# Where the rows of a cached page lie in SBUF: one key in each of 128 partitions, or eight keys in each of 16

## The chip, the cores and the metric

The kernel runs on one core of one Trainium2 chip. The metric is the device time of one launch in microseconds, as the median of several runs. A profiled execution of the kernel before serves to read where the time goes.

## What is computed

One step of a decoder of two layers for two groups of requests that share the weights: a prompt of 512 new tokens, and eight samples ("requests") with four new tokens each and 1024 cached tokens. Each layer runs a matrix memory (mLSTM) beside a sparse attention, merges both, and ends with a feed-forward part. The change is in the attention of the samples. Their cache lies in pages of 128 tokens, eight pages for a sample, wherever the page table says:

```python
ki_past = cache_kidx[l, page_table].reshape(B, past, IDX_DIM)          # 64 floats for a token
scores = einsum('bth,bths->bts', w, relu(einsum('bthd,bsd->bths', qi, ki_all)))
idx, valid = top 256 keys by score, of those not later than the query
kg, vg = cache_k[l, phys, off], cache_v[l, phys, off] of those keys     # 4 heads of 64 floats for a token
p = softmax(where(valid, q . kg, -inf));  o = p @ vg
```

The kernel attends to all 1056 keys and adds a mask of 0 or -1e30 in place of a gather.

## The kernel before, in words

Everything is float32. The weights come in slabs through a ring of two buffers; large products are split in a high and a low part and run as three products on TensorE (PE). The program is written for five engines by hand: what stands in `sync_layer`, `pool_layer`, `act_layer`, `tensor_layer` and `vector_layer` runs on SP, POOL, ACT, PE and DVE in that order, with semaphores between them, and the loop over the two layers has all engines meet at its end. Both layers run the same instructions.

Cached pages are read in three places of a layer; each page is one DMA whose source row is read from the page table first (`page`, `value_load`).

- **Index keys.** `load_index_keys(b)` on SP loads sample b's eight pages (32 KB each) into `ki_pages`, two samples deep; the load of b waits until PE has turned sample b-2 (`s_kiturn`). PE turns one page after the other (`turn_index_keys`, line 1324 in `tensor_layer`), 128 keys on the partitions becoming 128 columns, and `index_dots` multiplies with the index queries. After a ReLU, `relu_s` holds 1056 columns for each sample in the order of the keys, a matmul with `wS` (line 1379) sums the heads, and DVE picks the 256 largest by 32 rounds of `pick_sample` and makes the mask `pen_s`.
- **Keys.** `load_keys(b)` on SP (line 587) loads sample b's eight pages of 128 KB into the 2048 columns of `K_PLACE[b]`. Samples 0, 1 and 6 come early (and sample 7 from POOL); samples 2 to 5 come after the state stores have landed (`s_stored`), 4 and 5 into a piece of `proj` that is free only once the prompt's heads are turned (`s_a_turned`). PE takes the samples by twos: `turn_keys(i, hf)` (line 1574) waits for `k_in` of both samples and turns 64 blocks of 128x128 altogether, `sample_logits` (line 1584) multiplies with the queries, `finish_logits` (line 1596) adds the mask through a matmul with `rep`.
- **Values.** `load_values(b)` on POOL (line 764, sample 1 on SP) loads into `V_PLACE[b]`; `sample_values` (line 1615) multiplies the turned probabilities with one page after the other. POOL loads sample 7's keys (line 771), then values 2 and 3, 4 and 5 (after PE has turned the first pair's keys of sample 0 and 1), and 6 and 7 (after PE has turned samples up to 5).

Before, a page lands with one token in each partition: page g of sample b fills columns 256 g to 256 g + 255 of all 128 partitions.

```python
sp.dma_start(k_pages(b)[:, g, :], A["cache_k"][page(b * PAGES + g), :, :].rearrange("a p d -> p (a d)")).then_inc(k_in[b], 16)
```

Of the kernel before, what the change touches and what calls it, by code (L numbers as in the profile page):

```python
# [21 lines left out]
P = 128  # L22
# [4 lines left out]
NS = DB * DT  # L27
# [3 lines left out]
PAGE = 128  # L31
PAGES = 8
PAST = PAGE * PAGES
CONV_ROW = 568
POOL = DB * PAGES * 5 // 4
MH = 4
KVH, QH, IH, HD = 4, 8, 8, 64
DFF = 2816
# [30 lines left out]
ROWS_AT, FOLD_AT = 4, (None, 1, 1, 1, 6)  # L69
SMALL = [(0, 64, IK), (64, 68, MI), (68, 76, IK + 64), (76, 96, 0), (96, 100, MI + MH)]  # L70
ROW_KEY, ROW_IN, ROW_W, ROW_FORGET, NSMALL = 0, 64, 68, 96, 100
# [3 lines left out]
def slots_before(i):  # L75
# [7 lines left out]
CONST = [("ident", P), ("ones", P), ("cos", 160), ("sin", 160), ("bcm", NS), ("blk", DB), ("rep", 2 * P),  # L83
         ("sel", MH * P), ("newpen", NS), ("pen0", P)]
CAT = {}
# [6 lines left out]
def build(nc, A, O):  # L92
    ctx = ExitStack()
    with ctx:
# [32 lines left out]
        s_kipage_in0 = sem("kipage_in0")  # L127
        s_kipage_in1 = sem("kipage_in1")
# [147 lines left out]
        tails = sb("tails", 8 * 27)  # L276
        negM = sb("negM", T, MH)
        gcols = sb("gcols", 64)
# [19 lines left out]
        def ps(bank, n=1):  # L298
            return psum[:, 512 * bank:512 * (bank + n)]

        def const(name, rows=P):
            a, n = CAT[name]
            return con[0:rows, a:a + n]
# [9 lines left out]
        x_spill = nc.dram_tensor("x_spill", (P, KT * T), F32).ap()  # L313
        negM_rows = nc.dram_tensor("negM_rows", (MH, SEQ), F32).ap()

        def conv_place(m):
            return (x, 2048 + CONV_ROW * m) if m < MH else (qk2, 2048 + CONV_ROW * (m - MH))

# [12 lines left out]
        va = proj[:, 7440:8720].rearrange("p (t c) -> p t c", t=5)  # L331
        mv = proj[:, 8720:11300].rearrange("p (t h c) -> p t h c", t=5, h=MH)
        mo = proj[:, 11300:13860].rearrange("p (t c) -> p t c", t=5)
# [14 lines left out]
        pen_s, row_parts = mask_buf[0:NS, :], mask_buf[:, 0:512]  # L348
        rm, ra = pen[0:MH, 0:T], pen[0:MH, T:2 * T]
        relu_p = R4[:, 0:1024].rearrange("p (s c) -> p s c", s=2)  # L350
        relu_s = R4[:, 0:2 * KEYS].rearrange("p (g c) -> p g c", g=2)
        ki_pages = R4[:, 2400:3424].rearrange("p (s g d) -> p s g d", s=2, g=PAGES)
        wx = R4[0:NS, 3500:3756]

# [5 lines left out]
        wS = small[:, 32:96].rearrange("p (g c) -> p g c", g=2)  # L360
# [46 lines left out]
        K_PLACE = (cq0, cq1, first0, first1, spare0, spare1, x0, r0)  # L407
        V_PLACE = (odd0, odd1, x1, r1, cq0, cq1, spare0, spare1)

        def k_pages(b):  # L410
            return K_PLACE[b].rearrange("p (g c) -> p g c", g=PAGES)

        def v_pages(b):
            return V_PLACE[b].rearrange("p (g c) -> p g c", g=PAGES)


        k_in = (s_kpage_in0, s_kpage_in1, s_kpage_in2, s_kpage_in3, s_kpage_in4, s_kpage_in5, s_kpage_in6, s_kpage_in7)
        v_in = (s_vpage_in0, s_vpage_in1, s_vpage_in2, s_vpage_in3, s_vpage_in4, s_vpage_in5, s_vpage_in6, s_vpage_in7)
# [95 lines left out]
        def sync_layer(block, l):  # L514
            @block.sync
            def _(sp):
# [17 lines left out]
                def page(i):  # L534

                    return bass.ds(l * POOL + sp.value_load(pages[0:1, i:i + 1], min_val=0, max_val=POOL - 1), 1)

                def load_index_keys(b):
                    for g in range(PAGES):
                        src = A["cache_kidx"][page(b * PAGES + g), :, :].rearrange("a p d -> p (a d)")  # L540
                        sp.dma_start(ki_pages[:, b % 2, g, :], src).then_inc(s_kipage_in0 if b % 2 == 0 else s_kipage_in1, 16)

                load_slab(2)
                sp.dma_start(pen[0:MH, 0:2 * T], A["gate_rows"][:, :]).then_inc(s_gate_in, 16)
# [39 lines left out]

                def load_keys(b):
                    for g in range(PAGES):
                        sp.dma_start(k_pages(b)[:, g, :], A["cache_k"][page(b * PAGES + g), :, :].rearrange("a p d -> p (a d)")).then_inc(k_in[b], 16)

                load_keys(0)
                load_keys(1)  # L590
                for g in range(PAGES):
                    sp.dma_start(v_pages(1)[:, g, :], A["cache_v"][page(PAGES + g), :, :].rearrange("a p d -> p (a d)")).then_inc(v_in[1], 16)
                sp.wait_ge(s_out_free, OUT0)
                sp.wait_ge(s_a_s, 4 * QH)
                sp.wait_ge(s_negm_bc, 16)
# [38 lines left out]
        def pool_layer(block, l):  # L634
            @block.gpsimd
            def _(pool):
# [72 lines left out]
                for k in range(KT):  # L709
                    low_chunk(3, k)  # L710
                    if k in (3, 5, 7):
                        j = k // 2 - 1
# [47 lines left out]
                def load_values(b):  # L760

                    for g in range(PAGES):
                        row = pool.value_load(pages[0:1, b * PAGES + g:b * PAGES + g + 1], min_val=0, max_val=POOL - 1)
                        pool.dma_start(v_pages(b)[:, g, :], A["cache_v"][bass.ds(l * POOL + row, 1), :, :].rearrange("a p d -> p (a d)")).then_inc(v_in[b], 16)

                pool.wait_ge(s_num, MH)
                load_values(0)
                pool.wait_ge(s_c_sum, 1)
                for g in range(PAGES):
                    row = pool.value_load(pages[0:1, 7 * PAGES + g:7 * PAGES + g + 1], min_val=0, max_val=POOL - 1)  # L770
                    pool.dma_start(k_pages(7)[:, g, :], A["cache_k"][bass.ds(l * POOL + row, 1), :, :].rearrange("a p d -> p (a d)")).then_inc(k_in[7], 16)
                pool.wait_ge(s_stored, 16 * STORES)
                load_values(2)
                load_values(3)
# [320 lines left out]
        def tensor_layer(block, l):  # L1095
            @block.tensor
            def _(pe):
# [145 lines left out]
                for k, squares in enumerate(((0, 1), (2, 3, 4), (5, 6, 7))):  # L1243
                    token_chunk(0, k)
                    for i in squares:
                        mm = sum_squares(s_sq1, i)
# [5 lines left out]
                for t, (c, r) in enumerate(TILES):  # L1252
                    mm = pe.transpose(ps(5)[0:r, t:t + 1], rstd_in[0:1, c:c + r], ident[0:1, 0:1])
# [5 lines left out]
                for t, (c, r) in enumerate(TILES):  # L1259
                    mm = pe.transpose(ps(7)[0:r, 80 * t:80 * t + ROW_W + IH], small_rows[0:ROW_W + IH, c:c + r], ident[0:ROW_W + IH, 0:ROW_W + IH])  # L1260
# [38 lines left out]
                for g in range(2):  # L1299
                    mm = pe.transpose(ps(7)[:, 288 + NS * g:288 + NS * g + NS], wx[:, P * g:P * g + P], ident[0:NS, 0:NS])  # L1300
# [6 lines left out]
                for i in range(3 * IH // 2):  # L1307
                    if i >= 1:
                        pe.wait_ge(s_relu_done, 2 * i)
                    for n in (2 * i, 2 * i + 1):  # L1310
                        j, h = n // IH + 1, n % IH
# [40 lines left out]
                for b in range(DB):  # L1352
                    r0 = NS * (b % 4)
                    mm = pe.matmul(ps(7)[r0:r0 + NS, NS * (b // 4):NS * (b // 4) + NS], qiTs[:, b, :], kiTs, start=True, stop=True)
# [21 lines left out]
                pe.wait_ge(s_qt_copied, 6)  # L1376
                for c, n, dst in ((0, 512, ps(4)), (512, 512, ps(5)), (PAST, NS, ps(7))):
                    for g in range(2):
                        mm = pe.matmul(dst[0:NS, 0:n], wS[:, g, :], relu_s[:, g, c:c + n], start=(g == 0), stop=(g == 1))
                mm.then_inc(s_sscore, 1)  # L1380

                def prompt_step(n):
# [79 lines left out]
                for m in range(8):  # L1462
                    mm = pe.transpose(ps(0, 2)[0:27, P * m:P * m + P], tails[:, 27 * m:27 * m + 27], ident)
                mm.then_inc(s_tail_turned, 1)
                pe.wait_ge(s_a_tok, 4)
                for h in range(MH):
                    q, k = conv_row(h)[:, s0:T], conv_row(MH + h)[:, s0:T]
# [4 lines left out]
                    mm = pe.matmul(ps(3)[:, 2 * P + DB * h:2 * P + DB * h + DB], sel,  # L1472
                                   winter.rearrange("p (b t) -> p b t", b=DB)[:, :, 3], start=True, stop=True)
# [3 lines left out]
                for h in range(MH):  # L1477
                    mm = pe.transpose(ps(5)[0:NS, P * h:P * h + P], cqs[:, NS * h:NS * h + NS], ident)
# [3 lines left out]
                for h in range(MH):  # L1482
                    mm = pe.matmul(ps(2, 2)[0:NS, 256 * h:256 * h + P + 1], sds[:, h, :], mv[0:NS, 4, h, :], start=True, stop=True)
# [25 lines left out]
                for h in range(MH):  # L1509
# [8 lines left out]
                    for t in range(4):  # L1518
                        for s in range(t + 1):
                            mm = pe.matmul(ps(4, 2)[:, 256 * t:256 * t + P + 1], sd[h % 2][:, s, P * t:P * t + P],  # L1520
                                           mv[:, s, h, :], start=(s == 0), stop=(s == t))
# [6 lines left out]
                for s in range(4):  # L1528
                    mm = pe.matmul(ps(3)[0:1, :], ones[:, 0:1], kw[:, s, :, :].rearrange("p h d -> p (h d)"), start=(s == 0), stop=(s == 3))
# [7 lines left out]
                for p in range(2):  # L1537
                    mm = pe.transpose(ps(7)[:, NS * p:NS * p + NS], qk[0:NS, 4, 8 + 2 * p:10 + 2 * p, :].rearrange("p h d -> p (h d)"), ident[0:NS, 0:NS])
# [13 lines left out]
                for h in range(MH):  # L1552
# [3 lines left out]
                    for t, (c, r) in enumerate(TILES):  # L1556
                        mm = pe.transpose(ps(2 * (h % 2), 2)[:, c:c + r], htok[0:r, t, h, :], ident[0:r, 0:r])
# [30 lines left out]
                def finish_logits(g):  # L1588
                    new = logit_parts(g, kTb[0])[2][0]
                    for b in range(4 * g, 4 * g + 4):  # L1590
                        for p in range(2):
                            pe.matmul(new[NS * (b % 4):NS * (b % 4) + NS, :], s_q[:, p, b, :], kTnew[:, p, :], start=(p == 0), stop=False,
                                      skip_group_check=True)
                    pe.wait_ge(s_sample_mask, 1)
                    for (dst, _), (c, w) in zip(logit_parts(g, kTb[0]), ((0, 512), (512, 512), (PAST, NS))):
                        mm = pe.matmul(dst, const("rep", NS)[:, P * g:P * g + P], pen_s[:, c:c + w], start=False, stop=True,
                                       skip_group_check=True)
                    mm.then_inc(s_s_logits, 1)

# [37 lines left out]
                for g in range(2):  # L1637
                    pe.wait_ge(s_s_rows_ready, g + 1)
                    for p in range(2):
                        mm = pe.transpose(ps(1)[:, P * (2 * g + p):P * (2 * g + p) + P], s_rows[g][:, P * p:P * p + P], ident)  # L1640
# [655 lines left out]
```

## Time and profile before

| what | value |
|---|---|
| median of 3 runs | 1992.64 us (1991.05 to 1995.6) |
| profiled execution, its own time | 1987.02 us |
| span of its trace, first to last instruction | 1985.4 us |
| mean granted TensorE clock | 0.943 of full speed |
| PE busy | 1800.8 us, 91% |
| DVE, POOL, ACT busy | 1206.4, 524.5, 451.2 us |
| moved by DMA | 179.27 MB in 194951 packets, mean 90 GB/s |

PE is busy nine tenths of the span, so what PE waits for sets the time. The page lists the span in 40 slices of about 50 us; layer 0's sample attention is in the ninth to eleventh slice, layer 1's near 1430 to 1505 us. The chain of waits that the page follows back from the last instruction reaches only over the last 11 us (a barrier ends it), so the waits have to be read stage by stage.

### The profile page before, as it was taken

Reading aid. Unit: us, or ns where it says so; the run is one execution under the profiler, and the core shown is the slowest. Engines: PE = TensorE matmul, PEld = TensorE weight load, DVE = VectorE, ACT = ScalarE, POOL = GpSimd, SP = SyncE. Lnnn points to the kernel's source line nnn. Section 1 sums busy time; section 2 is a strip of 40 time slices with the busy share of each in tenths; the row PEclk is TensorE's granted clock in tenths of the full one; section 3 lists DMA queues with packets and bytes.
Section 4 is the critical chain, followed back from the end, with each engine's and each line's share of the span. In section 5 each row is a group of like instructions: output and inputs, shape, how many; then the busy total and the mean of one; then the engine's idle time right before and its main releaser. Section 6 shows DMA issues by size and latency. Waiting matters only on the chain. (4 is left out here: it accounts for less than half of the span.)

```text
span 1985.4 us, 31387 instructions
## 1 busy us (share of the span) xinstructions
PE 1800.8 (91%) x11947; PEld 1525.3 (77%) x11947; DVE 1206.4 (61%) x2106; ACT 451.2 (23%) x946; POOL 524.5 (26%) x484
## 2 busy tenths in 40 slices
PE   6988899886899999999979878998678999999997
PEld 4755677643599999989957456775447999999997
DVE  5677997479135555555456789866762455555653
ACT  2233224333211000050033232342341200001300
POOL 3544430224421211100046434202345111111000
PEclk9999899687999999999989989996789999999999
DMA  6120410316422222233322122112463122322333
GB/s 209 57 85 15 126 43 1 109 49 210 175 85 86 85 85 86 73 70 88 101 103 94 43 67 74 43 36 74 124 203 131 61 85 87 97 96 77 70 88 118
DMA packets 194951, 179.27 MB, mean 90 GB/s; under 512 B 42502, under 2 KB 168822, under 8 KB 194022
## 3 DMA queue, kind: packets, MB, share of 16 engines
q1 hardware_dynamic: 188646, 160.37, 26.2%
q0 software_dynamic: 6144, 16.79, 2.7%
q8 instruction: 97, 1.59, 0.3%
q14 instruction: 64, 0.52, 0.1%
HBM read 162.94 MB, written 14.18 MB: 89 GB/s over the span
## 5 line engine op out<-in xcount | busy, mean ns | idle before, releaser
L1222 PE MATMUL psum<-x_high,w_split_odd 128*128 128x272 f32 x1408 | 238.5, 289 | 2.3 <-DVE x_low L2103 2.3
L1222 PE MATMUL psum<-x_high,w_split_even 128*128 128x272 f32 x1408 | 237.6, 288 | 0.0
L788 POOL TENSOR_TENSOR rawr<-rawr,pen 128x544 f32<-128x544 f32 x44 | 98.5, 2238 | 467.0 <-ACT rawr L1086 467.0
L1203 PE MATMUL psum<-h_high,w_split_even 128*128 128x272 f32 x1232 | 204.9, 287 | 1.7 <-issue 1.7
L1222 PEld LDWEIGHTS psum<-x_high,w_split_odd 128*128 128x128 f32 x1408 | 199.8, 188 | 3.3 <-issue 3.1
L1222 PEld LDWEIGHTS psum<-x_high,w_split_even 128*128 128x128 f32 x1408 | 199.6, 189 | 0.0
L672 POOL TENSOR_TENSOR ring_low<-ring,h_high 128x512 fp32r<-128x512 f32 (+1 forms) x112 | 196.6, 1755 | 9.0
L1203 PEld LDWEIGHTS psum<-h_high,w_split_even 128*128 128x128 f32 x1232 | 173.4, 188 | 2.6 <-issue 2.5
L2107 DVE TENSOR_TENSOR rawr<-psum,pen 128x544 f32<-128x544 f32 x44 | 31.9, 725 | 228.1 <-PE psum L1222 215.0
L1144 PE MATMUL psum<-h_high,x_high 128*128 128x512 f32 (+1 forms) x336 | 147.1, 438 | 16.9 <-DVE x_low L1684 16.9
L2081 DVE CAST w_split_even<-ring 128x256 fp32r<-128x256 f32 (+1 forms) x198 | 100.7, 509 | 101.4 <-PE psum L1203 77.2
L1222 PE MATMUL psum<-x_low,w_split_even 128*128 128x272 f32 x704 | 145.1, 288 | 0.0
L1222 PE MATMUL psum<-x_low,w_split_odd 128*128 128x272 f32 x704 | 145.1, 288 | 0.0
L655 POOL CAST h_high<-ring 128x512 fp32r<-128x512 f32 x80 | 63.2, 790 | 287.7 <-issue 151.1
L1144 PE MATMUL psum<-h_high,x_low 128*128 128x512 f32 (+1 forms) x336 | 137.9, 410 | 0.0
L1144 PE MATMUL psum<-ring_low,x_high 128*128 128x512 f32 (+1 forms) x336 | 137.2, 408 | 0.0
L1086 ACT ACTIVATE rawr<-rawr 128x544 f32<-128x544 f32 x44 | 29.1, 661 | 470.9 <-DVE rawr L2107 470.9
L2082 DVE TENSOR_TENSOR w_split_even<-ring,w_split_even 128x256 fp32r<-128x256 f32 (+1 forms) x198 | 119.5, 604 | 6.8
L1222 PEld LDWEIGHTS psum<-x_low,w_split_even 128*128 128x128 f32 x704 | 110.6, 189 | 0.0
L1222 PEld LDWEIGHTS psum<-x_low,w_split_odd 128*128 128x128 f32 x704 | 110.6, 188 | 0.0
L1144 PEld LDWEIGHTS psum<-h_high,x_high 128*128 128x128 f32 (+1 forms) x336 | 66.0, 196 | 56.7 <-issue 28.7
L1837 DVE MAX8 small<-mask_buf 32x8 f32<-32x1056 f32 x64 | 79.6, 1243 | 0.9
(389 smaller groups left out, 3545.2 us busy)
## 6 DMA issues: line engine op xcount, KB each, us to landing
ring<-in_w_gate_up_dram SPq DMA_DIRECT2D x44, 1024.0 KB, 6.6
ring<-in_w_in_dram SPq DMA_DIRECT2D x15, 2048.0 KB, 7.8
ring<-in_w_down_dram SPq DMA_DIRECT2D x16, 1408.0 KB, 7.3
ring<-in_w_out_dram SPq DMA_DIRECT2D x4, 2048.0 KB, 9.9
x_spill<-x SPq DMA_DIRECT2D x2, 2176.0 KB, 11.7
x<-x_spill SPq DMA_DIRECT2D x2, 2176.0 KB, 13.6
R<-in_cache_kidx_dram SPq DMA_DIRECT2D x128, 32.0 KB, 1.8
ring<-in_state_C_dram SPq DMA_DIRECT2D x16, 256.0 KB, 4.4
```

What stands on the lines that cost most here:

```text
L655: pool.tensor_copy(chunk_high(s, k), slab_view(1 + s)[:, k, :]).then_inc(s_w_high, 1)
L672: pool.tensor_tensor(out, whole, high.bitcast(F32), ALU.subtract).then_inc(s_w_low, 1)
L788: pool.tensor_tensor(sig(f), sig(f), rstd_ffn.rearrange("p (h t) -> p h t", h=2), ALU.mult).then_inc(s_silu_scaled, 1)
L1086: act.activation(sig(f), sig(f), ACT.Silu).then_inc(s_gate_silu, 1)
L1144: mm = pe.matmul(ps(t)[0:r, :], v[:, k, c:c + r], w, start=(k == 0 and q == 0), stop=(k == KT - 1 and q == 2))
L1203: mm = pe.matmul(out[:, 512 * hf:512 * hf + HALF], down_part(c, w)[:, cols], v[:, HALF * hf:HALF * hf + HALF], start=(k == 0 and q == 0), ...
L1222: mm = pe.matmul(out[:, 512 * hf:512 * hf + HALF], w_part(f, w)[:, k, u, :], v[:, k, HALF * hf:HALF * hf + HALF], start=(k == 0 and q == 0 ...
L1837: step(dve.max(m8[0:NS, :], pen_s[:, :]))
L2081: step(dve.tensor_copy(high, whole))
L2082: return dve.tensor_tensor(low, whole, high.bitcast(F32), ALU.subtract)
L2107: dve.tensor_tensor(sig(f), halves(FFN0 + 2 * f), rstd2, ALU.mult).then_inc(s_gate_scaled, 1)
```

## The change

A page now lands in 16 partitions, eight tokens behind each other in each: page g of sample b fills partitions 16 g to 16 g + 15, and partition q holds tokens 8 q to 8 q + 7 of the sample's 1024. The DMAs keep their number, their bytes, their queues and their places in the order; each has 16 rows of 8 KB (keys, values) or 2 KB (index keys) where it had 128 rows of 1 KB or 256 bytes. On no engine does an instruction move, appear or go; the DMAs of the pages differ in shape, and eight of PE's matmuls in a layer in their strides.

What PE takes as block j is now the tokens 8 q + j over the partitions q, so turned keys, logits, probabilities and values run in the order (j, q). `index_dots` gives scores in that order too. The picking keeps key order: the matmul of line 1379 reads its moving operand with a step of 128 elements for eight elements, then one on, and writes its result without gaps; the mask's matmul of line 1596 reads `pen_s` with a step of eight elements, and writes without gaps. The 32 new tokens of the samples stay as they were.

```diff
+RUN = PAGE // PAGES
...
+        def relu_keys(g, c, n):
+            return relu_s[:, g, 0:PAST].rearrange("p (j q) -> p q j", j=PAGES)[:, c // PAGES:(c + n) // PAGES, :]
+        def own_order(ap):
+            return ap.rearrange("p (q j) -> p q j", j=PAGES)
+        def run_order(ap):
+            return ap.rearrange("p (j q) -> p j q", q=PAGE)
...
-                        src = A["cache_kidx"][page(b * PAGES + g), :, :].rearrange("a p d -> p (a d)")
-                        sp.dma_start(ki_pages[:, b % 2, g, :], src).then_inc(s_kipage_in0 if b % 2 == 0 else s_kipage_in1, 16)
+                        src = A["cache_kidx"][page(b * PAGES + g), :, :].rearrange("a (p j) d -> p (a j d)", j=PAGES)
+                        sp.dma_start(ki_pages[RUN * g:RUN * g + RUN, b % 2, :, :].rearrange("p g d -> p (g d)"), src).then_inc(s_kipage_in0 if b % 2 == 0 else s_kipage_in1, 16)
...
-                        sp.dma_start(k_pages(b)[:, g, :], A["cache_k"][page(b * PAGES + g), :, :].rearrange("a p d -> p (a d)")).then_inc(k_in[b], 16)
+                        sp.dma_start(K_PLACE[b][RUN * g:RUN * g + RUN, :], A["cache_k"][page(b * PAGES + g), :, :].rearrange("a (p j) d -> p (a j d)", j=PAGES)).then_inc(k_in[b], 16)
...
-                        pool.dma_start(v_pages(b)[:, g, :], A["cache_v"][bass.ds(l * POOL + row, 1), :, :].rearrange("a p d -> p (a d)")).then_inc(v_in[b], 16)
+                        pool.dma_start(V_PLACE[b][RUN * g:RUN * g + RUN, :], A["cache_v"][bass.ds(l * POOL + row, 1), :, :].rearrange("a (p j) d -> p (a j d)", j=PAGES)).then_inc(v_in[b], 16)
...
-                        mm = pe.matmul(dst[0:NS, 0:n], wS[:, g, :], relu_s[:, g, c:c + n], start=(g == 0), stop=(g == 1))
+                        out, keys = (own_order(dst[0:NS, 0:n]), relu_keys(g, c, n)) if c < PAST else (dst[0:NS, 0:n], relu_s[:, g, c:c + n])
+                        mm = pe.matmul(out, wS[:, g, :], keys, start=(g == 0), stop=(g == 1))
...
-                        mm = pe.matmul(dst, const("rep", NS)[:, P * g:P * g + P], pen_s[:, c:c + w], start=False, stop=True,
+                        out, keys = (run_order(dst), pen_s[:, 0:PAST].rearrange("p (q j) -> p j q", j=PAGES)[:, c // PAGE:(c + w) // PAGE, :]) \
+                            if c < PAST else (dst, pen_s[:, c:c + w])
+                        mm = pe.matmul(out, const("rep", NS)[:, P * g:P * g + P], keys, start=False, stop=True,
```

The values of sample 1 (SP) and the keys of sample 7 (POOL) change in the same way.

## Rows read from the trace of the kernel before

**Rows 1.** The page: busy time of each engine, and its share.

```profile
PE 1800.8 (91%) x11947; PEld 1525.3 (77%) x11947; DVE 1206.4 (61%) x2106; ACT 451.2 (23%) x946; POOL 524.5 (26%) x484
```

**Rows 2.** Waits of PE: engine, line, waited for: us in total, times, longest.

```profile
PE psum L1324 <- DMA R<-in_cache_kidx_dram: 17.5, 8, 3.4
...
PE psum L1574 <- DMA proj<-in_cache_k_dram: 12.1, 2, 6.3
```

**Rows 3.** Timeline of PE, sample attention: start, us, line, shape, [idle before <- releaser].

```profile
472.59 1.09 PE L1574 MATMUL psum<-con,ring 128*128 128x128 f32 x8
...
481.52 1.09 PE L1574 MATMUL psum<-con,proj 128*128 128x128 f32 x8
488.91 1.97 PE L1574 MATMUL psum<-con,proj 128*128 128x128 f32 x8 [6.29 <-DMA proj<-in_cache_k_dram]
...
1464.58 1.97 PE L1574 MATMUL psum<-con,proj 128*128 128x128 f32 x8 [5.78 <-DMA proj<-in_cache_k_dram]
```

**Rows 4.** Timeline of SP's queue in the same stage.

```profile
450.88 16.88 SPq L587 DMA_DIRECT2D ring<-in_cache_k_dram  x16
468.53 17.70 SPq L587 DMA_DIRECT2D proj<-in_cache_k_dram  x16
```

**Rows 5.** Timeline of POOL in the same stage: the first and the last of 32 pages.

```profile
449.84 0.54 POOL L771 DMA_DIRECT2D R<-in_cache_k_dram  x1 [0.72 <-issue]
...
485.74 0.54 POOL L764 DMA_DIRECT2D cq<-in_cache_v_dram  x1 [0.61 <-issue]
```

**Rows 6.** Stretches with page loads: from:to, us, clock, DMA engines' busy share, GB/s.

```profile
349.50:366.00 16.50, 1.00 0.38 114
438.50:450.80 12.30, 0.91 0.94 280
451.00:467.70 16.70, 0.60 0.74 223
468.50:486.20 17.70, 0.98 0.75 227
```

**Rows 7.** Stretches with transfers into or from 24 or 32 partitions, same columns.

```profile
1.80:10.20 8.40, 1.00 0.98 357
...
9.80:10.10 0.30, 1.00 1.11 437
10.30:10.90 0.60, 1.00 1.00 129
385.90:386.60 0.70, 0.50 0.58 140
```

**Rows 8.** DMA issues of the program's start, and index keys: KB each, us to landing.

```profile
R<-in_cache_kidx_dram SPq DMA_DIRECT2D x128, 32.0 KB, 1.8
...
proj<-in_x_prompt_dram SPq DMA_DIRECT2D x1, 2048.0 KB
...
con<-in_consts_dram SPq DMA_DIRECT2D x1, 772.0 KB
...
pen<-in_state_conv_dram SPq DMA_DIRECT2D x3, 96.0 KB
...
proj<-in_x_sample_dram SPq DMA_DIRECT2D x1, 128.0 KB
```

**Rows 9.** SP's issue of one DMA, ns min/median/max: 128 rows, and 8 rows.

```profile
L541 SPq DMA_DIRECT2D R<-in_cache_kidx_dram x128: 332/333/741, 55.9 to 1202.7; - x128
...
L495 SPq DMA_DIRECT2D vec<-in_g_ffn_dram x3: 283/283/314, 3.9 to 1856.1; - x3
```

**Rows 10.** Groups by form: the matmuls whose reads get strides, count, busy us, ns.

```profile
L1596 PE MATMUL psum<-mask_buf,con 32*128 32x512 f32 x16 | 7.9, 613 | 0.0
L1379 PE MATMUL psum<-R,small 128*32 128x512 f32 x16 | 7.2, 595 | 0.0
```

**Rows 11.** Timeline: SP loads index keys, PE waits for them.

```profile
200.76 25.94 SPq L541 DMA_DIRECT2D R<-in_cache_kidx_dram  x24
...
210.49 1.06 PE L1324 MATMUL psum<-con,R 128*64 128x128 f32 x4 [3.34 <-DMA R<-in_cache_kidx_dram]
```

More of the change, by code:

```diff
@@ L591, in _ @@
                 for g in range(PAGES):
-                    sp.dma_start(v_pages(1)[:, g, :], A["cache_v"][page(PAGES + g), :, :].rearrange("a p d -> p (a d)")).then_inc(v_in[1], 16)
+                    sp.dma_start(V_PLACE[1][RUN * g:RUN * g + RUN, :], A["cache_v"][page(PAGES + g), :, :].rearrange("a (p j) d -> p (a j d)", j=PAGES)).then_inc(v_in[1], 16)
                 sp.wait_ge(s_out_free, OUT0)
@@ L770, in _ @@
                     row = pool.value_load(pages[0:1, 7 * PAGES + g:7 * PAGES + g + 1], min_val=0, max_val=POOL - 1)
-                    pool.dma_start(k_pages(7)[:, g, :], A["cache_k"][bass.ds(l * POOL + row, 1), :, :].rearrange("a p d -> p (a d)")).then_inc(k_in[7], 16)
+                    pool.dma_start(K_PLACE[7][RUN * g:RUN * g + RUN, :], A["cache_k"][bass.ds(l * POOL + row, 1), :, :].rearrange("a (p j) d -> p (a j d)", j=PAGES)).then_inc(k_in[7], 16)
                 pool.wait_ge(s_stored, 16 * STORES)
```

## The prediction

> **What bounds the kernel now.** First the busy times: PE works 91% of the span [rows 1], so time is lost or won where PE waits. Then PE's waits, searched for cached pages [rows 2]: PE waits 17.5 us for index keys, in eight places, and 12.1 us for keys, in two places, one in each layer. The waits on values and on the other keys are nil. So 29.6 us is all that faster page loads could give, 1.5% of the time. Third the two key waits themselves [rows 3]: 6.29 and 5.78 us, both at the first block of samples 4 and 5. Fourth who makes them late [rows 4]: SP issues 32 pages without a gap, samples 2 and 3 from 450.88 and 4 and 5 from 468.53 to 486.23, and PE goes on at 488.91, 2.7 us behind the last issue. SP's issue rate, 35.3 us for 32 pages or 1.1 us each, sets this stage, not the transfers. POOL's queue issues 32 pages of its own in the same stretch [rows 5], 449.84 to 486.28. Last the transfers [rows 6]: with one queue issuing (349.5 to 366), the DMA engines are busy 0.38 of the time at 114 GB/s, so a page of 131 kB holds them 0.38 x 131 / 114 = 0.44 us. The two-queue stretch gives the same price, 0.75 x 131 / 227 = 0.43 us, at a share of 0.74 and 0.75. So a quarter of the stage's transfer time is left. That reserve is what the change draws on.
>
> **The transfers, where the sum is decided.** The change gives each page 16 long rows in 16 partitions, in place of 128 short ones. No row of before has that shape, so its price s (us in which one key or value page holds the DMA engines) is bounded by the nearest.
>
> The cheap end is the load of x_sample at the program's start. The first three transfers are 772, 2048 and 128 KB [rows 8], 3.02 MB together; 8.4 us at 357 GB/s, 3.00 MB, have passed by 10.2 us [rows 7]. So x_sample, 32 rows of 4 KB, is the end of that stretch, and 9.8 to 10.1 runs at 437 GB/s. At that rate a page of 131 kB takes 0.30 us, less than now. The dear end is what comes right behind it in the queue: state_conv, 96 KB in 24 rows of 4 KB into 24 partitions. From 10.3 to 10.9 the DMA engines are as busy as before, share 1.00, and move 129 GB/s [rows 7]. The store of 24 such rows at 385.9 moves 140. So rows that are long but lie in few partitions can move at a third of the rate. A page at 129 GB/s takes 1.02 us, and if the rate goes with the partitions (16 for 24, 86 GB/s), 1.52 us.
>
> Two things speak for a value between. Pages g and g + 1 lie in different partitions, and so mostly do the pages that two queues have in flight, so one page's slow end can overlap the next page's start. And the load of 32 partitions showed no loss while it lasted, which a reserve behind the DMA engines would explain: its loss would then be hidden in the slow rows that follow. I take the middle between 0.30 and 1.02, 0.66, rounded up to 0.7 us, since the dear end goes beyond 1.02; for the range both ends stay.
>
> The stage then needs 64 x 0.7 = 44.8 us where the issue gives 35.3, so the keys of sample 5 land 9.5 us later; the point from which anything is lost is s = 35.3 / 64 = 0.55 us. PE has no cover here, it waits already [rows 3]. Samples 2 and 3 would be late too (16 of SP's pages with 16 of POOL's between them take 22.4 us in place of 16.9, and PE is ready at 472.59), but that is the start of the same delay, not added to it. It only splits the wait in two.
>
> **What stands ahead of it.** From 438.5 to 450.8 the state stores and eight value pages from POOL keep the DMA engines busy 0.94 of 12.3 us [rows 6], and SP starts the 32 pages only when those stores have landed. Eight pages at 0.7 in place of 0.44 are 2.1 us more, of which 0.7 us find room: 1.4 us.
>
> **What becomes a little shorter.** SP issues index keys without a break, 24 pages in 25.94 us, and PE waits 3.34 us for them [rows 11]; here too the issue sets the pace. An issue takes 0.33 us with 128 rows and 0.28 with eight [rows 9]; for 16 rows I take 0.03 us less, on 48 pages of a layer 1.4 us. That a page of 32 KB lands earlier than the 1.8 us of now [rows 8] I count as 0.1. Together 1.5 us less in each layer, between 0 and 3.
>
> **What is hidden.** Samples 0, 1 and 6 load more than 60 us ahead of PE's use; SP's pages alone come more than 1 us apart, and their transfers have that time. The values of samples 6 and 7 are gated by PE's turning of sample 5, and move with it. POOL's issue may become shorter; nobody waits for it, and if s is large it only makes POOL's pages crowd SP's sooner. The order of the pages in both queues is as before.
>
> **The strided matmuls.** The eight matmuls of a layer run as 16 instructions of about 0.6 us, 15.1 us in both layers [rows 10], all on PE's path. They have as many columns as before. Lower bound nothing, since no work goes; upper bound twice their time, 15.1 us more, as the dearest of what one read more for each element could cost. I take nothing, the same instruction's own row, and keep the upper end for the range. The Trainium skill, in "SBUF — State Buffer", section "Door 1: The DMA port swizzle", notes SBUF lines of 16 bytes and a penalty for each access that crosses to a new one, so that four float32 is the largest free step; the change steps by eight and by 128. It would speak for a loss, and by it the upper end of 15.1 us would stand in the sum; no strided read of that length in the trace shows it.
>
> **The sum.** Each layer: + 9.5 (keys) + 1.4 (stores) - 1.5 (index keys) = + 9.4 us. The second wait leaves PE's clock low for another stretch: after the present one eight matmuls take 1.97 us where 1.09 is usual [rows 3], so I add 1 us. Twice 10.4 is 20.8 us, on the profiled execution's 1987.0 us 2007.8; the median of the runs lies 5.6 us above that execution, and with the same distance the forecast is 2013 us.
>
> **Rivals.** *A, the transfers stay hidden* (s at 0.55 or below, as the load of x_sample has it). For it: at 437 GB/s the shape costs nothing, and each page has 16 rows to handle in place of 128. Against it: the 129 GB/s behind that load. Then only the issue counts: 1.5 us of index keys, 32 x 0.03 = 1.0 us ahead of sample 5's keys and 0.3 us earlier landing, 2.8 us in each layer, 1987 us as a median. With any cost of the strides it is no change. This is the case on the other side: it decides below s = 0.55.
>
> *B, the pages go one behind another at the rate of few partitions* (s of 1.02 or more). Then 64 pages take 65.3 us, 30 us more than the issue, and eight pages ahead of the stores 3.9 us more; with the index keys and the clock (- 1.5 + 1) that is 33.4 us in each layer, 2059 us; at s = 1.52, worked out in the same way, 2131. For it: both rows of 24 partitions. Against: the overlap named above, and the row of 32 partitions at full rate. The Trainium skill, in "SBUF — State Buffer", section "Door 1: The DMA port swizzle", has this as a rule: 16 partitions reach four of 16 ports, and 104 GB/s were measured there against 328 on all partitions. By it a page takes 1.26 us, an estimate from that page, and the sum would be about 45 us in each layer; the 129 GB/s for 24 partitions agree with it, the 437 for 32 do not.
>
> *C, the strides cost and the transfers don't*: A with up to 15.1 us, 1993 to 2002 us.
>
> **How the numbers follow.** Two runs of this kernel can be told apart from about 0.2%, 4 us. The forecast's mechanism with s between 0.55 and 1.0 has 0.5; A 0.27, half of it past 4 us of gain and half within; B 0.16; C 0.07, mostly slower. Slower: 0.5 + 0.16 + 0.05 = 0.71; no change: 0.135 + 0.025 = 0.16; faster 0.13. The range leaves out A's better half and B's upper half: 1987 to 2062 us.
>
> **What would show it.** After the change, PE's wait at the block of samples 4 and 5 should be about 14 us in place of 6 (with a new one at samples 2 and 3), the DMA share of that stretch near 1 with fewer GB/s, and the issues of SP as dense as now. A page alone (349.5 to 366) should show a share of 0.6 or more: under 0.5 is A, over 0.95 is B. The matmuls of lines 1379 and 1596 at 0.6 us show the strides as free. I am wrong if the wait shrinks, if the pages cost more than their issue interval, or if a wait for index keys grows.

## The result, and the profile after

The changed kernel takes 2069.5 us (median; 2067.8 to 2078.2) where the kernel before takes 1994.1 (1991.1 to 1999.6): a ratio of 1.0405, 95% interval 1.0379 to 1.043: 75 us more by the medians, 81 by the ratio. The profiled execution of the changed kernel is the longest of its four runs, 2078.2 us with a span of 2076.6, 91 us longer than the profiled one of before. Its rows therefore overstate the loss by about a fifth.

The busy times, to be laid beside [rows 1]: PE is busy 34.4 us longer and its share falls.

```profile
PE 1835.2 (88%) x11947; PEld 1538.0 (74%) x11947; DVE 1203.2 (58%) x2106; ACT 451.8 (22%) x946; POOL 517.4 (25%) x484
```

PE's waits for cached pages (engine, line, waited for: us in total, times, longest), beside [rows 2]. Line 1588 is line 1574 of before, 1337 is 1324.

```profile
PE psum L1588 <- DMA proj<-in_cache_k_dram: 42.0, 4, 14.2
PE psum L1588 <- DMA ring<-in_cache_k_dram: 29.9, 2, 15.1
PE psum L1337 <- DMA R<-in_cache_kidx_dram: 20.4, 8, 4.6
```

The two key waits of 12.1 us have become six of 71.9 us, 59.8 us more. The timeline of PE in layer 0 (start, us, line, [idle before <- releaser]), beside [rows 3], shows three in the layer: at samples 3 and 4, both new, and at sample 5, where the one of before was. PE waits for the two samples of a pair one after the other.

```profile
492.19 1.97 PE L1588 MATMUL psum<-con,ring 128*128 128x128 f32 x8 [14.80 <-DMA ring<-in_cache_k_dram]
...
509.32 1.97 PE L1588 MATMUL psum<-con,proj 128*128 128x128 f32 x8 [7.80 <-DMA proj<-in_cache_k_dram]
525.50 1.97 PE L1588 MATMUL psum<-con,proj 128*128 128x128 f32 x8 [14.21 <-DMA proj<-in_cache_k_dram]
```

Who makes them late is not SP's issue, which is as dense as in [rows 4]; its last key page goes out at 489.1, and the last wait ends 36 us later.

```profile
454.82 16.60 SPq L600 DMA_DIRECT2D ring<-in_cache_k_dram  x16
472.20 16.87 SPq L600 DMA_DIRECT2D proj<-in_cache_k_dram  x16
```

It is the transfers. The stretches of [rows 6] again (from:to, us, clock, the DMA engines' busy share, GB/s): first one queue alone, then both queues, then the 34 us after SP's last issue.

```profile
352.00:368.50 16.50, 1.00 0.43 119
455.00:472.00 17.00, 0.50 0.99 124
472.50:489.00 16.50, 0.80 1.04 119
489.00:523.00 34.00, 0.65 1.02 124
```

With two queues the DMA engines are full at 119 to 124 GB/s, where [rows 6] has 223 and 227 at a share of 0.75. In the last stretch a page holds them 131 kB x 1.02 / 124 = 1.08 us, and 64 such pages take 69 us. SP's first key page goes out at 454.8, and PE gets sample 5's keys at 525.5, 71 us later. The other part of the loss is in the two matmuls (groups by form: count, busy us, ns of one), beside [rows 10]:

```profile
L1612 PE MATMUL psum<-mask_buf,con 32*128 32x512 f32 x16 | 15.7, 1109 | 0.0
L1393 PE MATMUL psum<-R,small 128*32 128x512 f32 x16 | 14.2, 1041 | 0.0
```

They take 14.8 us more. It is not the clock that lengthens them. Eight index-score matmuls here, and the same eight before (from:to, us, busy us (count), clock):

```profile
251.40:258.20 6.80, 6.80 (x8) 1.00 0.00 0
```

```profile
251.40:254.80 3.40, 3.40 (x8) 1.00 0.00 0
```

A mask matmul takes 1.09 us where the clock is 1.00 (layer 1, at 1564.4) and 1.09 us where it is 0.50 (layer 0, at 543.9). The remaining growth of PE's busy time, 34.4 - 14.8 = 19.6 us, is mostly matmuls that are the same as before and ran at the lower of the two clocks, behind the new waits and behind the mask: the values 5.3 us, the logits 5.1 and the turning of the keys 4.6.

### The profile page after: what moved, and what is told of

The parts are those of the page before. It is cut to its first block and busy times, and to the rows that moved or that the text cites. A ratio compares the mean times of both kernels' runs of the same rounds, so it can differ in the third digit from the quotient of the medians.

```text
span 2076.6 us, 31387 instructions
## 1 busy us (share of the span) xinstructions
PE 1835.2 (88%) x11947; PEld 1538.0 (74%) x11947; DVE 1203.2 (58%) x2106; ACT 451.8 (22%) x946; POOL 517.4 (25%) x484
```

## The experiments

The order of the keys matters neither to picking the largest scores nor to a sum over keys, so pages in another order need no strides as long as keys, values and index keys share it. So each half of the change can be built alone. All ratios are to the kernel before, run on the same chip (medians 1988.6 to 1990.4 us).

**Strided reads alone.**

```
# pages as before; both matmuls read their 512 columns as in the changed kernel
out, keys = (own_order(dst), relu_keys(g, c, n))              # stride 128
out, keys = (run_order(dst), pen_s ... "p (q j) -> p j q")    # stride 8
```

> The kernel before with the strided reads alone: its pages land one key to a partition as before, while the mask and index-score matmuls walk the keys in the changed kernel's stride (the walk now only permutes the order of the keys against each other, so mask and tokens no longer belong together). Theory 'strides are paid for in full': the 16 matmuls of each of the two lines take 1.04 and 1.11 us instead of 0.60 and 0.61, +14.8 us in the two layers together, nothing stands beside them that could hide it: 2009 us (2006 to 2012). Rival 'the longer matmuls run into waits that shrink by as much': 1994 to 2000 us with the key wait of each layer shorter than the 6.29 and 5.78 us of before.

2015.8 us, ratio 1.0137 (1.0079 to 1.0194). Other than the expectation says, mask and tokens do belong together: the second walk undoes the first. The matmuls take 1.04 and 1.11 us as in the changed kernel, and the key waits stay (13.6 us in all). So the strides cost 25 us, even more than the 14.8 of the matmuls, which neither theory has. PE by stretches of layer 0 (from:to, us, busy us, clock): ahead of the first mask matmuls, these, the logits behind them, and most of the first value matmuls.

```profile
498.80:507.40 8.60, 7.89 (x49) 1.00 0.35 99
507.70:511.85 4.15, 4.15 (x19) 0.71 0.77 251
511.90:517.50 5.60, 5.60 (x17) 0.61 1.04 374
...
524.50:529.50 5.00, 5.00 (x49) 0.50 0.00 0
```

The clock falls to its lower level, 1.2 GHz, in a stretch in which PE has no gap. Three later kernels go after that.

**Pages alone.**

```
-out, keys = (own_order(...), relu_keys(g, c, n)) ...     # both matmuls
+mm = pe.matmul(dst[0:NS, 0:n], wS[:, g, :], relu_s[:, g, c:c + n], ...)
```

> The changed kernel without the strided reads: pages in 16 partitions, eight keys behind each other, and both matmuls read contiguously (all keys, values and index keys then stand in one other order, and the picking of the top keys and the sum over them don't depend on it). Theory 'two costs that add': the key waits of the samples stay (about 37 and 35 us a layer instead of 6), the strided matmuls fall back to 0.6 us: 2054 us (2049 to 2060). Rival 'they overlap': under 2045 or over 2062 us.

2059.0 us, ratio 1.0336 (1.028 to 1.0393). The waits for keys are those of the changed kernel, 71.3 us. Most of the loss is the pages. The time is in the range of "two costs that add", yet they add only in part: the strides cost 25 us alone, and beside the pages 10.5 by the medians (2069.5 - 2059.0), 14 by the ratios. The stretches with both queues:

```profile
457.32:474.32 17.00, 0.62 1.00 127
474.82:491.32 16.50, 0.67 1.02 122
```

**The same 16 rows, not in neighbours.**

```
-K_PLACE[b][RUN * g:RUN * g + RUN, :]
+K_PLACE[b][g:P:PAGES, :]          # values and index keys likewise
```

> The kernel of pages without strided reads, with one edit: the 16 rows of a page go to partitions g, g+8, g+16, ... instead of 16 neighbours; rows stay 8 KB long, 16 a page, from the same tokens. Theory 'neighbouring partitions share a narrow entrance' (16 neighbours 122 GB/s, so 64 pages take 68 us): the rows now come in through entrances all along the 128 partitions, a page holds the engines 0.35 to 0.55 us with both queues at work, the key waits fall back to 6 to 10 us a layer: 1992 to 2005 us. Rival 'an 8 KB row is slow as such, or a partition takes only 7.6 GB/s': as the kernel of pages, 2054 us (2049 to 2060), and still about 122 GB/s when both queues are at work.

2017.9 us, ratio 1.0129 (1.0074 to 1.0184): 41 of the 69 us gone, and in neither range. The stretches with both queues:

```profile
459.29:476.29 17.00, 0.60 0.73 210
476.79:493.29 16.50, 0.98 0.70 205
```

SP's issue in the timeline (16 pages in 19.49 us, in place of 16.60), and by line (ns of one issue, min/median/max):

```profile
459.29 19.49 SPq L600 DMA_DIRECT2D ring<-in_cache_k_dram  x16
```

```profile
L600 SPq DMA_DIRECT2D ring<-in_cache_k_dram x32: 495/496/561, 459.3 to 1479.1; - x32
```

The transfers are free again: 0.73 x 131 / 210 = 0.46 us a page, close to the 0.43 to 0.44 of before. Rows of 8 KB, 16 rows, 16 partitions and the same source addresses are all still there, so none of these is the cause; that the partitions are neighbours is. What is left is another cost. A destination in steps of eight partitions takes SP 496 ns to issue instead of 315, one page every 1.27 us instead of 1.09. The keys wait 24.1 us in all, and the index keys, which go at SP's pace, 35.5 instead of 17.5; these 12 and 18 us cover the 27.5 that are left of the loss.

**32 neighbours, rows of 4 KB; 64 neighbours, rows of 2 KB.**

```
+K_PLACE[b][32 * (g % 4):32 * (g % 4) + 32, 1024 * (g // 4):1024 * (g // 4) + 1024]
+K_PLACE[b][64 * (g % 2):64 * (g % 2) + 64, 512 * (g // 2):512 * (g // 2) + 512]
```

> The kernel of pages without strided reads, with one edit: a page lands in 32 neighbouring partitions, four keys (4 KB) behind each other, two pages side by side in a partition's buffer. Theory 'neighbouring partitions share an entrance': twice the partitions, twice the rate, about 244 GB/s with both queues at work, 0.54 us a page, 34 us for the 64 pages, as long as their issue takes: 1992 to 2008 us. Rival 'a long row is slow as such': halfway in row length between 1 KB (0.43 us) and 8 KB (1.07 us), about 0.75 us a page, 48 us for 64 pages, +13 us a layer in the waits: 2015 to 2030 us. Rival 'each partition takes 7.6 GB/s, wherever it lies': as the first theory here, so this kernel does not tell these two apart, only the spread one does.

> The kernel of pages without strided reads, with one edit: a page lands in 64 neighbouring partitions, two keys (2 KB) behind each other. With both queues at work 16 neighbours gave 122 to 127 GB/s at a DMA share of 1.0, 32 neighbours 214 to 217 GB/s at 0.94 to 1.04. Theory 'neighbouring partitions share an entrance, its width grows with their number': 64 neighbours are no bound, the share falls to 0.70 to 0.80 at the 221 to 228 GB/s that the issue gives, key waits 5 to 8 us a layer: 1985 to 1996 us. Rival 'the share of 1.0 of the 32 neighbours was the row length's': share 0.85 to 0.95 at the same rate, same time.

With 32 neighbours 1994.7 us, ratio 1.0007 (0.9979 to 1.0035): the loss is gone. The engines are just full at the rate that the issue asks for, 0.58 to 0.63 us a page:

```profile
456.20:473.20 17.00, 0.60 0.94 214
473.70:490.20 16.50, 0.98 1.04 217
```

With 64 neighbours 2016.5 us, ratio 1.0119 (1.0079 to 1.0158), in neither range. The transfers behave as the first theory says, the issue does not (the stretches, the timeline of SP and its issue by line, PE's wait for index keys):

```profile
457.35:474.35 17.00, 0.60 0.73 211
474.85:491.35 16.50, 1.00 0.78 216
```

```profile
457.35 19.01 SPq L600 DMA_DIRECT2D ring<-in_cache_k_dram  x16
```

```profile
L600 SPq DMA_DIRECT2D ring<-in_cache_k_dram x32: 468/468/526, 457.4 to 1469.2; - x32
```

```profile
PE psum L1337 <- DMA R<-in_cache_kidx_dram: 32.3, 8, 4.7
```

A page holds the engines 0.45 to 0.47 us, but each issue takes SP 468 ns, so the index keys come late as in the spread kernel (32.3 us). Why 16 or 32 neighbours take 315 ns, 128 take 333, 64 take 468 and 16 in steps 496 stays open.

**Do the two queues meet in one place?**

```
-for g in range(PAGES):            # GpSimd's values, and keys of sample 7
+for g in (4, 5, 6, 7, 0, 1, 2, 3):
```

> The kernel of pages without strided reads, with one edit: GpSimd's queue issues the eight pages of a sample in the order 4, 5, 6, 7, 0, 1, 2, 3 instead of 0 to 7; each page still goes to its own 16 partitions. In the changed kernel the two queues start their first pages within 2 us of each other and issue one page every 1.05 and 1.14 us, so both write into the same 16 partitions. Theory 'it is the meeting in one entrance that costs': half a sample apart, the two queues write through different entrances, each as fast as it is issued: key waits 6 to 15 us a layer instead of 36, 1993 to 2016 us. Rival 'a page in 16 partitions holds the engines 1.07 us whatever the other queue writes': no change, 2054 to 2062 us.

2055.8 us, ratio 1.0333 (1.0309 to 1.0358), the rival's. The stretches with both queues:

```profile
449.21:466.21 17.00, 0.60 1.02 131
466.71:483.21 16.50, 0.70 1.02 123
```

That is 1.02 to 1.09 us a page. The queues' pages don't have to go to the same partitions to hinder each other.

**Only SyncE's pages in 16 partitions.**

```
-pool.dma_start(V_PLACE[b][RUN * g:RUN * g + RUN, :], ...)    # and K_PLACE[7]
+pool.dma_start(v_pages(b)[:, g, :], ...)                      # 128 rows of 1 KB
```

> The kernel of pages without strided reads, with the 32 pages a layer that GpSimd's queue brings put back to one key to a partition (128 rows of 1 KB); SyncE's pages stay in 16 partitions. The two kinds then hold their tokens in different order, so a sample's keys no longer stand against its own values; nothing else is left out. Theory 'neighbouring partitions share an entrance, and pages of the two queues that go into the same one stop each other': SyncE's page drains at 122 GB/s or more, 1.07 us, as long as its issue takes (1.05 us), and GpSimd's rows spread over all entrances: key waits 6 to 12 us a layer, 1992 to 2006 us. Rival 'a page in 16 partitions holds the DMA engines 1.07 us, whatever else goes on': 32 x 1.07 + 32 x 0.44 = 48 us for what the issue does in 34, key waits 18 to 22 us a layer, 2012 to 2028 us.

2012.1 us, ratio 1.0122 (1.0095 to 1.0149), at the lower edge of the rival's range. The key waits are 25.9 us in all, 13 a layer: less than the rival's 18 to 22, and just above the first theory's 6 to 12.

```profile
448.21:465.21 17.00, 0.60 0.98 169
465.71:482.21 16.50, 0.77 1.04 172
```

Two pages, one of each kind, take 262 kB / 170 GB/s = 1.54 us at a full share, about what the two prices add up to: 1.08 + 0.44. This fits a price that belongs to the page in 16 neighbours, while a page over all partitions keeps its own; the two were not measured apart.

**The stride on the write instead of the read**, first on the kernel before, then on the changed kernel.

```
-out "p (q j) -> p q j", keys "p (j q) -> p q j"     # index scores: reads step by 128
+out "p (q j) -> p j q", keys "p (j q) -> p j q"     # reads runs of 64, writes step by 8
-out "p (j q) -> p j q", keys "p (q j) -> p j q"     # mask: reads step by 8
+out "p (j q) -> p q j", keys "p (q j) -> p q j"     # reads runs of 4, writes step by 128
```

> The kernel before with the order of keys turned and turned back in the same two matmuls as in the kernel of strided reads alone, but the stride is put on the write into PSUM: the index-score matmul reads runs of 64 neighbouring scores and writes every eighth column, the mask matmul reads runs of 4 and writes every 128th column. The second walk undoes the first, so nothing is left out. Theory 'the cost is in reading single elements at a stride (128 and 8 elements apart)': index scores back to 0.60 us each, mask 0.61 to 0.75 us, no fall of the clock behind them: 1989 to 1997 us. Rival 'a stride costs on whichever side it stands': 1.0 to 1.1 us each as with strided reads, 2010 to 2022 us.

> The changed kernel (pages in 16 partitions, order restored in both matmuls) with one edit: the stride stands on the write into PSUM instead of on the read, as in the kernel of write strides. Theory 'the changed kernel's slowdown is two parts that add, pages and strided reads': the strided part goes, what is left is the kernel of pages: 2053 to 2061 us, ratio 1.030 to 1.037 to before. Rival 'behind the long key waits the clock is at its lower level anyway, so that the strided reads cost less there than alone': the gain against the changed kernel (2069) is under 6 us, 2063 to 2070 us.

On the kernel before: 1987.5 us, ratio 1.0002 (0.9982 to 1.0022), 1.5 us under the range of the first theory and far from the rival's.

```profile
L1610 PE MATMUL psum<-mask_buf,con 32*128 32x512 f32 x16 | 7.9, 614 | 0.0
L1391 PE MATMUL psum<-R,small 128*32 128x512 f32 x16 | 7.2, 595 | 0.0
```

These are the figures of [rows 10]. Writing PSUM at a step of 8 or 128 columns is free here; reading single elements is what nearly doubles the time. On the changed kernel: 2056.4 us, ratio 1.0324 (1.0284 to 1.0365), 13 us under its 2069.5, and near the kernel of pages alone (2059.0).

**Each strided read alone, and contiguous matmuls in the place of the mask.**

```
e11: strided read in the index scores alone
e12: strided read in the mask alone
e13: for _ in range(2): mm = pe.matmul(dst, const("rep", NS)..., pen_s[:, c:c + w], ...)   # no stride
```

> The kernel before with the strided read in the index-score matmul alone (16 matmuls of 512 columns, element stride 128); the mask is read contiguously and so stands against other keys than it was made for, nothing is left out. In the kernel of both strided reads, +14.8 us of matmul time gave +25 us, and the clock fell to its lower level behind the mask matmuls. Theory 'each stride costs its own matmul time, the rest is the clock behind the mask matmuls': +7 us, 1994 to 1999 us. Rival 'the rest stands behind the index scores too': over 2003 us.

> The kernel before with the strided read in the mask matmul alone (16 matmuls of 512 columns, element stride 8); the scores stay in the order of before, so the mask stands against other keys than it was made for, nothing is left out. Theory 'its own matmul time and the lower clock behind it': +8 us of mask matmuls, and 10 us more of the value matmuls at half clock (0.58 instead of 0.38 us each): 2004 to 2012 us. Rival 'its own matmul time alone, the clock falls there by chance of phase': 1995 to 2000 us, value matmuls at 0.38 us.

> The kernel before with each of the 16 mask matmuls of 512 columns issued twice, contiguous as before (32 x 0.61 us instead of 16 x 0.61 us, +9.8 us, a little more than the strided read's 16 x 1.11 us adds, 7.8 us); the mask is added twice, nothing is left out. With the mask read at a stride the time was 16 us longer, of which 8 are its matmuls and the rest value matmuls at the lower clock. Theory 'TensorE waiting for single elements counts as little work and the clock falls behind it': with real matmuls in the same place the clock stays 1.0, value matmuls 0.38 us each: 1998 to 2002 us. Rival 'the fall is a matter of when that stage comes, not of what stands in it' (the kernel with two loads exchanged has it too, without any stride): value matmuls at 0.5 to 0.6 us here as well: 2006 to 2016 us.

Index scores alone: 1994.3 us, ratio 1.0007 (0.9984 to 1.003), for 7.0 us of matmul time; the interval ends at 6 us, so that these 7.0 are paid in full is not shown. Mask alone: 2006.2 us, ratio 1.0096 (1.0063 to 1.0129), for 7.8. Mask twice: 2002.9 us, ratio 1.0073 (1.0051 to 1.0095), between the two theories, for 10.9 in its profile. The value matmuls (four at a time in different columns of the array, so the rows of a group run beside each other and count once), of the mask alone, of the mask twice, and of the kernel with two loads exchanged that comes below:

```profile
L1628 PE MATMUL psum<-ring,proj 128*32 128x256 f32 x64 | 12.6, 579 | 0.0
```

```profile
L1616 PE MATMUL psum<-ring,proj 128*32 128x256 f32 x64 | 11.4, 534 | 0.0
```

```profile
L1622 PE MATMUL psum<-ring,proj 128*32 128x256 f32 x64 | 12.5, 575 | 0.0
```

Before, and in the kernel of pages alone:

```profile
L1615 PE MATMUL psum<-ring,proj 128*32 128x256 f32 x64 | 7.3, 381 | 0.0
```

```profile
L1628 PE MATMUL psum<-ring,proj 128*32 128x256 f32 x64 | 9.7, 471 | 0.0
```

The expectation of the mask alone counted this as 10 us; it is 5.3, and another 4.0 are the logits behind the first mask. With the 7.8 of the matmuls that is 17.1, where the kernel lost 16.4. The lower clock comes with contiguous matmuls in that place too, and it comes in the kernel of pages and in the one with exchanged loads, which have neither a stride nor a longer mask. So strided reads are not needed to bring it down. The profile of the mask twice is of its longest run (2020 us), so it can't say how often the clock falls there; whether the strides make it fall more often stays open. That it falls with the pages anyway, in one of the two layers of that profile, is a likely reason why the strides cost less beside them than alone; no run settles it.

**A faster kernel than before?** Since the issue of the queues binds the key stage of the kernel before [rows 3, 4], one exchange should take its waits away:

```
 sync:  load keys 2, 3, wait s_a_turned, keys 4, -keys 5 +values 3
 pool:  keys 7, wait s_stored, values 2, -values 3 +wait s_a_turned, keys 5, ...
```

> The kernel before (pages over 128 partitions, no strides) with two loads exchanged between the queues: the eight key pages of sample 5 go to GpSimd's queue behind the values of sample 2, and the values of sample 3 to SyncE's queue behind the keys of sample 4. Theory 'the key stage of the kernel before is bound by the issue of its queues, not by the transfers': keys of samples 4 and 5 are then issued side by side, both are in by about 481 us in layer 0, where TensorE starts to wait at 482.6, so the wait of 6.29 and 5.78 us goes, and with it the half clock behind it (2 to 3 us a layer): 1972 to 1982 us, 0.4 to 0.9 per cent under before. Rival 'the wait only moves, to the values of sample 3 or to the copies behind the transposes': 1986 to 1994 us.

1977.2 us, ratio 0.9939 (0.992 to 0.9959): faster than both kernels, by 0.6% against the one before. The waits for keys are gone from the list; PE turns sample 5 with a gap of 0.40 us behind ACT.

```profile
480.79 1.09 PE L1581 MATMUL psum<-con,proj 128*128 128x128 f32 x8
482.28 1.07 PE L1581 MATMUL psum<-con,proj 128*128 128x128 f32 x8 [0.40 <-ACT proj L1063]
```

## Why the prediction was right in kind and wrong in size

**Where the kernel stands, and what gives way: right.** The stage of the page loads was the place, and the keys of samples 3 to 5 became late while SP's issue stayed as dense. The exchange of two loads confirms the reading of [rows 3] to [rows 5]: the kernel before is bound there by issue, with transfers to spare.

**The price of a page: the step that failed.** The text had 0.30 us from the load into 32 partitions and 1.02 from the one into 24 [rows 7], and took 0.7, because one page's slow end could overlap the next page's start. No such gain shows: both queues together give about 1.08 us a page, 1.02 to 1.09 when the other queue writes other partitions (rotated order), and 1.54 for a pair when the other queue's pages are wide. At 1.08 us the 64 pages take 69 us, 34 more than the issue; the waits of a layer grew by 30.5 and 29.4 us where the text had 9.5 and one of clock. The dear row was of nearly the shape asked for, with the DMA engines full for its whole length; the cheap row showed 0.3 us of a transfer that ended there, and 32 neighbours page after page moved not its 437 GB/s but 214 to 217 with the engines full. The text let the cheap row halve the dear one. Rival B, with its 33.4 us a layer and 2059 us, to which the text gave a chance of 0.16, is what the pages did: 2059.0 us alone. The mechanism was B's; that the number is met so well is luck. B had 33.9 us a layer for keys and stores, where the waits for keys grew by 29.6 in the kernel of pages, and it had 1 us for the clock, where PE's busy time grew by 5.5 a layer (1811.7 us in place of 1800.8). The Trainium skill's rule that was cited with it ("SBUF — State Buffer", section "Door 1: The DMA port swizzle") has 104 GB/s for 16 partitions at 1 MiB and 109 as the limit; this trace has 119 to 131, above both, so the rule holds in kind and not in its figure. The text's "about 45 us in each layer" by that rule is the keys alone (64 x 1.26 - 35.3); with stores, index keys and clock as in B it is an estimated 51. For 32 partitions it gives 189 GB/s at that size and 218 as the limit, where the runs have 214 to 217 at a full share. By it 64 partitions should be no better than 32; here they moved 211 to 216 at a share of 0.73 to 0.78, so their limit lies higher in this use, in which one page and the next go to different halves; why stays open.

**The strided matmuls: the second step that failed.** Taken as nothing, with 15.1 us as the bound. It was 14.8 us of matmul time, and 10 to 16 us of the result (against the two kernels without strided reads, by medians and by ratios). The sentence on 16-byte lines of the Trainium skill ("SBUF — State Buffer", section "Door 1: The DMA port swizzle") speaks for it as the text said, and the trace agrees: steps of 8 and 128 floats nearly doubled the time, runs of four cost nothing. The pages alone, at 2059, would still have been in the range; with the strides the time was 2069.5, outside of it, since its upper end left out B together with the strides.

**The index keys: absorbed.** The issue did get shorter (315 ns in place of 333), SP began the 24 pages 1.1 us earlier than in [rows 11], and PE went on with the keys of sample 5 1.1 us earlier:

```profile
209.40 1.06 PE L1337 MATMUL psum<-con,R 128*64 128x128 f32 x4 [4.58 <-DMA R<-in_cache_kidx_dram]
...
234.34 0.52 PE L1173 MATMUL psum<-x_high,h_high 128*128 128x272 f32 x2 [2.43 <-ACT proj L834]
```

But the stage's last product waits for ACT, and starts at 234.34 as before (234.33). The gain of 1.5 us a layer was none. PE's waits for index keys grew in all, from 17.5 to 20.4 us, which the text named as a sign of being wrong; but they are 19.2 to 21.0 us in the six other kernels that keep the pages of before, so the growth is not the pages'.

**The stores ahead: near in size, by luck.** SP's pause between the last store and the first key page grew from 3.3 us to 3.8 here, and to 5.3 in the kernel of pages, so by 0.5 to 2.0; 1.4 was foretold. At the price that a page turned out to have, the same sum gives 4.4 (8 x (1.08 - 0.44) - 0.7).

**The second wait and the clock: right in kind, low in size.** Not one wait more but two in a layer, and each is followed by eight matmuls of 1.97 us. The waits at samples 4 and 5 came to 22.0 and 20.0 us in the two layers, where the text named about 14. For the lower clock it had 1 us a layer; outside the strided matmuls PE's busy time grew by 19.6 us in the profiled execution.

**The sign named for A misled.** A page alone was to show a share under 0.5 for A and over 0.95 for B. It shows 0.43 at 119 GB/s, where [rows 6] has 0.38, and yet B came. What tells is the landing (us from issue, min/median/max) of the key pages that go alone, samples 0 and 1 in layer 0; the changed kernel, then the one before:

```profile
DMA to landing us min/median/max: 2.8/3.0/3.4
```

```profile
DMA to landing us min/median/max: 1.9/2.0/2.1
```

The missing microsecond is there: 1.0 us more for each page, hidden because SP issues the next one only after 1.09 us. This fits the reserve behind the DMA engines that the text supposed: it would take up about one page, and with two queues never come empty. No run measured it apart.

## What to carry to other kernels

Price a DMA by where its partitions lie, not by their number alone (16 neighbours held the engines 1.08 us a page, 16 in steps of eight 0.46), and by the rate at which the engines are full, not by their share when the stream has pauses; a landing that grows while the share doesn't is the warning. Longer rows gained nothing here, where the issue is the bound, and the shape of the destination changes the issue too, so look at both. If a matmul must reorder float32 columns, read runs of at least four and put the step on the write.

## What the runs showed that was not expected

- 16 neighbouring partitions take 119 to 131 GB/s with the DMA engines full, 16 in steps of eight 205 to 210 at a share of 0.70 to 0.73, with the same rows.
- SP's issue of one page takes 315 ns (16 or 32 neighbours), 333 (128), 468 (64) or 496 (16 in steps of eight); with pages in the last two shapes the kernel takes some 27 us more.
- A float32 matmul of 512 columns whose reads step by 8 or 128 elements takes 1.11 and 1.04 us in place of 0.61 and 0.60; with the step on the PSUM side it takes 0.61 and 0.60. The mask's takes the same 1.09 us at the full and at the lower clock. The Trainium skill, in "PSUM — Partial Sum Buffer", section "Specifications (TRN2)", says that any non-contiguous pattern slows matmuls significantly; these two writes don't show it.
- The clock of the value matmuls fell in profiled executions of kernels with the mask's strided read, of the one with contiguous matmuls in its place, of the kernel of pages without strides, and of the faster one, which has neither and no wait for keys.
